# A four-layer block on one core: the forget and query products of the third layer's recurrence as a pair in seven products, with the attention levels of a head moved into the pair of the next head

### Which function is being tuned?

```python
def hgrn2(q, fz, v, lb, gain):
    qf = jax.nn.silu(q)
    f = lb + (1.0 - lb) * jax.nn.sigmoid(fz)
    logf = jnp.log(jnp.maximum(f, TINY))
    k = (1.0 - lb) * jax.nn.sigmoid(-fz)
    ...
    def step(S, inp):                      # one chunk of 64 tokens
        qt, kt, gt, vt = inp
        b = jnp.cumsum(gt, axis=2)
        o_inter = jnp.einsum('bhtk,bhkv->bhtv', qt * jnp.exp(b), S)
        rel = b[:, :, :, None, :] - b[:, :, None, :, :]
        att = jnp.einsum('bhtk,bhsk,bhtsk->bhts', qt, kt, jnp.exp(jnp.where(causal, rel, NEG_INF)))
        o = o_inter + jnp.einsum('bhts,bhsv->bhtv', att, vt)
        ...
    o = o * lax.rsqrt(jnp.mean(o * o, axis=-1, keepdims=True) + NORM_EPS)
    return o * gain

for layer in range(2):                     # the second block: layers 3 and 4
    h = rms_norm(x, norm_w[layer])
    if layer % 2 == 0:
        (a_q, a_f, a_i, a_g, ...) = jnp.split(h @ even_w_in[e], EVEN_SPLIT_AT, axis=-1)
        ya = hgrn2(a_q, a_f, a_i, lb_all[e], hgrn_norm_w[e]) * jax.nn.silu(a_g)
        yb = nsa(...) * jax.nn.silu(b_g)
        y = jnp.concatenate([ya, yb], axis=-1) @ even_w_out[e]
    ...
    x = x + y
return rms_norm(x, final_norm_w)
```

### What was edited?

A head's forget and query blocks become one pair of seven products (`fast_h`), for heads 1 to 15; head 0 keeps plain products, on tokens not yet scaled, and scales the two results. The levels of head i-1, its far keys and its product with the values stand between the products of head i's pair (after products 1 to 5), and those of head 15 between pieces of the next stage's products. The transposes of head i-1 stand in the middle of head i's gate product. The levels use three banks in place of four. VectorE's order in a head is written anew: output gate, masked copies between the sums of the pair, keys, queries, sums of logs, norm of head i-1, three combinations of the next head's weights, low decays, mix of head i-1. ScalarE's order follows.

Elsewhere: the norms take one function (`Abs_reciprocal_sqrt`) in place of `Ln` and `Exp`; at the start the squares are no longer interleaved with the tokens times the norm's weights (VectorE makes those now), the first weights load ahead of the large constants, and GpSimd raises the semaphores needed first before the others; the last norm multiplies a copy that already holds the weight, in five operations of VectorE, with five stores. In layer 4 the combinations for its second turn no longer wait for its first turn's products, since their scratch is free.

```diff
-        hgrn = Phase(HEADS, 4, [Load((4, 0, 1, 2)[n], tiles("w_hgrn", n), SLOT, n + 1) for n in range(4)])
+        hgrn = Phase(HEADS, 9, [Load((0, 1, 2, 4)[n], tiles("w_hgrn", n), SLOT, 6 + n) for n in range(4)], (3,))
...
+        fast_h = Fast(hgrn, ((0, 1, None),), 8, 48, True)
...
+        fast_h.spare, fast_h.spare_slots = [wides[2][:, 0:HALF_SLOT], wides[2][:, HALF_SLOT:SLOT], lower(3)], (3, 3, 3)
...
+        sums_h = [sums_in(mix_flat[:, 16 * T:32 * T], 8)[:, f] for f in range(4)]
...
+        fq, far_part = prob[:, :, 0:T], w6[:, 1, 1, 0:P]
...
+            fill(even1, even1.loads[0], 0, True)
...
-                    pe.wait_ge(lv_used, after(8 * i + max(pos - 3, 0)))
-                    dst = bank[LEVEL_BANKS[pos % 4]][:, 0:T]
+            kk, qs = w9[:, 0, :], w9[:, 1, :]
+
+            def levels(j, positions):
+
+                for pos in positions:
+                    lv = LEVEL_ORDER[pos]
+                    if pos == 0:
+                        pe.wait_ge(w_low, after(j + 1))
+                    if pos == 5:
+                        pe.wait_ge(w_high, after(8 * j + 8))
+                    pe.wait_ge(lv_used, after(8 * j + max(pos - 2, 0)))
+                    dst = bank[LEVEL_BANKS[pos % 3]][:, 0:T]
...
-                pe.wait_ge(hg_used, after(i))
-                product(hgrn, i, 1, bank[1], h_from=2 * KT)
-                pe.wait_ge(hf_in, after(i + 1))
-                values(hgrn, i, 2, bank[0])
-                pe.wait_ge(hq_used, after(i + 1))
-                product(hgrn, i, 3, bank[1], 0, 4)
-                pe.wait_ge(w_low, after(i + 1))
-                for pos, lv in enumerate(LEVEL_ORDER[0:5]):
-                    level(pos, lv)
-                product(hgrn, i, 3, bank[1], 4, 7)
-                pe.wait_ge(w_high, after(8 * i + 8))
-                for pos in range(5, 8):
-                    level(pos, LEVEL_ORDER[pos])
-                pe.wait_ge(h_mixed, after(i))
+            def far_keys(j):
+
+                pe.wait_ge(h_mixed, after(j))
                 pe.matmul(bank[4][:, 0:P], wide_b[:, 7, 0:P], wide_b[:, 7, P:T], start=True, stop=True)\
                     .then_inc(att_far, 1)
-                product(hgrn, i, 3, bank[1], 7, 9)
-                pe.wait_ge(lv_used, after(8 * i + 8))
-                pe.wait_ge(att_ready, after(i + 1))
-                pe.wait_ge(hv_ready, after(i + 1))
+
+            def attend(j):
+
+                pe.wait_ge(lv_used, after(8 * j + 8))
+                pe.wait_ge(att_ready, after(j + 1))
+                pe.wait_ge(hv_ready, after(j + 1))
                 pe.matmul(bank[5][:, 0:P], small[:, 0:P], vN[:, 0:P], start=True, stop=True)
                 pe.matmul(bank[5][:, P:T], small[:, P:T], vN[:, P:T], start=True, stop=False)
-                pe.matmul(bank[5][:, P:T], near[:, 0:P], vN[:, 0:P], start=False, stop=True).then_inc(ho_ready, 1)
-                product(hgrn, i, 3, bank[1], 9, KT)
-                pe.wait_ge(hv_ready, after(i + 1))
-                if last:
-                    product(cmp_in, 0, 0, bank[0])
-                else:
-                    product(hgrn, i + 1, 0, bank[0])
-                pe.wait_ge(ho_norm, after(i + 1))
+                pe.matmul(bank[5][:, P:T], far_part, vN[:, 0:P], start=False, stop=True).then_inc(ho_ready, 1)
+
+            def turn_output(j):
+
+                pe.wait_ge(ho_norm, after(j + 1))
                 for tt in range(2):
                     mm = pe.transpose(bank[4][:, tt * P:(tt + 1) * P], w6[:, 0, 0, tt * P:(tt + 1) * P], ident)
                 mm.then_inc(ht_ready, 1)
 
-            wait_load(pe, hgrn, 0, 0)
-            unscaled(lambda k: tile(hgrn, 0, k), bank[0][:, 0:T], raw_last, 2 * KT, lambda: norm_pair(1))
-            with pe.Fori(0, HEADS - 1) as i:
+            def head(i, first):
+
+                f_pair = fast_h.number(i, 0)
+                if first:
+                    wait_load(pe, hgrn, 0, 0)
+                    unscaled(lambda k: tile(hgrn, 0, k), bank[0][:, 0:T], raw_last, 2 * KT, lambda: norm_pair(1))
+                    wait_load(pe, hgrn, 0, 1)
+                    for k in range(KT):
+                        mm = pe.matmul(bank[1][:, 0:T], tile(hgrn, 1, k), raw_last[:, k, :], start=k == 0,
+                                       stop=k == KT - 1)
+                    mm.then_inc(used, 6)
+                    pe.wait_ge(h_ready, after(3 * KT))
+                else:
+                    j = i - 1
+                    pe.wait_ge(hv_ready, after(i))
+                    block_products(fast_h, i, 0, of_h, sums_h, 48, None, ((hg_used, after(i)),),
+                                   ((1, lambda: levels(j, (0, 1, 2))), (2, lambda: levels(j, (3, 4))),
+                                    (3, lambda: levels(j, (5, 6))), (4, lambda: (levels(j, (7,)), far_keys(j))),
+                                    (5, lambda: attend(j))))
+                pe.wait_ge(first_read, after(2 * f_pair + 2))
+                values(hgrn, i, 2, bank[0])
+                pe.wait_ge(later_read, after(5 * f_pair + 5))
+                product(hgrn, i, 3, bank[1], 0, 8)
+                if not first:
+                    turn_output(i - 1)
+                product(hgrn, i, 3, bank[1], 8, KT)
+
+            head(0, True)
+            with pe.Fori(1, HEADS) as i:
                 head(i, False)
-            head(HEADS - 1, True)
...
+            last = HEADS - 1
+            pe.wait_ge(hv_ready, after(HEADS))
+            product(cmp_in, 0, 0, bank[0], 0, 4)
+            levels(last, (0, 1, 2))
+            product(cmp_in, 0, 0, bank[0], 4, 8)
+            levels(last, (3, 4, 5))
+            product(cmp_in, 0, 0, bank[0], 8, 12)
+            levels(last, (6, 7))
+            far_keys(last)
+            product(cmp_in, 0, 0, bank[0], 12, KT)
             pe.wait_ge(hg_used, after(HEADS))
-            product(cmp_in, 0, 1, bank[1])
+            product(cmp_in, 0, 1, bank[1], 0, 4)
+            attend(last)
+            product(cmp_in, 0, 1, bank[1], 4, KT)
+            turn_output(last)
...
-                st.mark(s.activation(unused[:, :], ccol("eps"), ACT.Ln))
+                st.mark(s.activation(unused[:, :], ccol("ones", 0, 1), ACT.Abs_reciprocal_sqrt))
                 st.settle()
                 s.wait_ge(sum_ready, after(n + 1))
-                st.mark(s.activation(rstd[:, :], bank[7][:, 0:T], ACT.Ln, bias=ccol("eps"), scale=1.0 / D))
-                st.settle()
-                s.activation(rstd[:, :], rstd[:, :], ACT.Exp, scale=-0.5).then_inc(rms_guess, 1)
+                s.activation(rstd[:, :], bank[7][:, 0:T], ACT.Abs_reciprocal_sqrt, bias=ccol("eps"), scale=1.0 / D)\
+                    .then_inc(rms_guess, 1)
...
             for c in range(4):
                 s.wait_ge(x_in[c], 16)
                 s.activation(mix[:, 4 * c:4 * c + 4, :], x[:, 4 * c:4 * c + 4, :], ACT.Square).then_inc(squares, 1)
-                for k in range(4 * c, 4 * c + 4):
-                    keep_raw(x[:, k, :], pcol("g_even", k, 1), raw[:, k, :])
-            s.wait_ge(con_in, 16)
+            s.wait_ge(ones_in, 16)
             norm(0)
...
             block_reads(fast2, 4, 0, 8, 1, g_both, raw_last, pcol("g_final"))
             norm_pair()
 
-            with s.Fori(0, HEADS) as i:
-                st.enter(i, 4)
+            def gate_of(j):
+
+                s.wait_ge(used, done(hgrn, j, 9))
+                s.wait_ge(hq_used, after(j + 1))
+                s.activation(gate[:, :], bank[1][:, 0:T], ACT.Tanh, scale=0.5).then_inc(hg_tanh, 1)
+
+            def keep_far(j):
+
+                s.wait_ge(att_far, after(j + 1))
+                s.activation(far_part, bank[4][:, 0:P], ACT.Copy).then_inc(att_ready, 1)
+
+            def squares_of(j):
+
+                s.wait_ge(ho_ready, after(j + 1))
+                for tt in range(2):
+                    st.mark(s.activation(w6[:, 1, 0, tt * P:(tt + 1) * P], bank[5][:, tt * P:(tt + 1) * P], ACT.Square,
+                                         accum_out=stat[:, 0, tt, 0:1]))
+
+            def log_of():
+
+                st.settle()
+                st.mark(s.activation(stat[:, 1, :, 0], stat[:, 0, :, 0], ACT.Ln, bias=ccol("eps"), scale=1.0 / P))
+
+            def guess_of():
+
+                st.settle()
+                s.activation(stat[:, 2, :, 0], stat[:, 1, :, 0], ACT.Exp, scale=-0.5).then_inc(ho_guess, 1)
+
+            def head(i, first):
+
+                st.enter(0 if first else i - 1, 1 if first else 4)
+                f_pair = fast_h.number(i, 0)
+                if not first:
+                    first_reads(fast_h, i, 0, fq, None, lambda: keep_far(i - 1))
+                    squares_of(i - 1)
                 s.wait_ge(hf_in, after(i + 1))
                 s.activation(w2[:, 1, :], w2[:, 0, :], ACT.Exp, scale=-1.0).then_inc(hf_exp, 1)
+                s.wait_ge(later_read, after(5 * f_pair + 5))
+                s.wait_ge(hg_used, after(i))
```

(224 more changed lines are left out.)

87 lines of the change are left out of this document (31 added, 56 removed).

### What did one profiled run look like?

How to read it: one execution, slowest core, us unless ns; L and a number is a source line. 1 busy time by engine, 2 the same in 40 slices (tenths; PEclk the granted TensorE clock), 3 DMA queues, 4 the chain that set the end, 5 groups by cost and what they waited for, 6 DMA issues and landing times.

```text
span 2705.0 us, 52730 instructions
## 1 busy us (share of the span) xinstructions
PE 2667.6 (99%) x20004; PEld 2512.4 (93%) x20004; DVE 1581.2 (58%) x3479; ACT 605.1 (22%) x1399; POOL 280.6 (10%) x473
## 2 busy tenths in 40 slices
PE   8999999999999999999999999999999999999997
PEld 6888889989999999899999999999999999999997
DVE  6666666565555556544444442555555565778855
ACT  3121221120011012333333330122211012334401
POOL 0111010010010000222222220111210000000000
PEclk9999999999999999999999999999999999999999
DMA  6344333444444444333333325333333444444542
GB/s 241 133 147 140 132 132 124 158 160 162 165 159 161 156 157 171 125 124 124 130 134 124 125 104 213 127 136 127 145 133 142 162 163 156 166 169 155 186 156 109
DMA packets 63739, 401.02 MB, mean 148 GB/s; under 512 B 6800, under 2 KB 13472, under 8 KB 17440
## 3 DMA queue, kind: packets, MB, share of 16 engines
q1 hardware_dynamic: 62976, 397.62, 41.1%
q0 software_dynamic: 672, 2.11, 0.5%
HBM read 397.60 MB, written 2.11 MB: 148 GB/s over the span
## 4 chain that ended last, share of the span: by engine, by line
PE 95%; DVE 3%; issue 1%; ACT 1%; DVEq 0%; POOLq 0%; ACTq 0%
PE psum L583 52%; PE psum L529 24%; PE psum L538 6%; PE psum L847 2%; PE psum L1008 1%; PE psum L657 1%; PE psum L756 1%; PE psum L664 1%; PE psum L1017 1%; PE psum L969 1%; PE psum L680 1%; PE psum L690 1%; PE psum L911 1%; PE psum L558 1%; PE psum L967 0%
## 5 line engine op out<-in xcount | busy, mean ns | idle before, releaser
L529 PE MATMUL psum<-h,ring 128*128 128x256 f32 x3008 | 675.7, 380 | 0.5 <-DVE h L1531 0.5
L529 PEld LDWEIGHTS psum<-h,ring 128*128 128x128 f32 x3008 | 560.7, 190 | 84.5 <-issue 13.5
L583 PE MATMUL psum<-h,ring 128*128 128x128 f32 x3664 | 438.4, 276 | 4.8 <-DVE prob L2267 4.1
L583 PEld LDWEIGHTS psum<-h,ring 128*128 128x128 f32 x3664 | 424.0, 193 | 6.0 <-DVE prob L2267 4.5
L583 PE MATMUL psum<-mix,ring 128*128 128x128 f32 x3514 | 420.5, 276 | 0.4
L583 PEld LDWEIGHTS psum<-mix,ring 128*128 128x128 f32 x3514 | 405.5, 192 | 2.7 <-DVE near L1606 1.4
L1613 DVE TENSOR_TENSOR near<-psum,near 128x128 f32<-128x128 f32 x113 | 32.9, 292 | 351.9 <-PE psum L583 351.9
L538 PEld LDWEIGHTS psum<-ring,h 128*128 128x128 f32 x1536 | 175.3, 192 | 1.2
L538 PE MATMUL psum<-ring,h 128*128 128x128 f32 x1536 | 175.4, 275 | 0.0
L1081 ACT ACTIVATE w<-psum 128x128 f32<-128x128 f32 x87 | 24.1, 277 | 542.3 <-PE psum L583 542.3
L1573 DVE TENSOR_TENSOR ring<-ring 128x1024 f32<-128x1024 f32 x113 | 139.4, 1234 | 0.0
(11 more groups left out here) (442 smaller groups left out, 3694.9 us busy)
## 6 DMA issues: line engine op xcount, KB each, us to landing
ring<-w_out SPq DMA_DIRECT2D x80, 1024.0 KB, 5.3
ring<-w_odd SPq DMA_DIRECT2D x64, 1024.0 KB, 5.0
ring<-w_hgrn SPq DMA_DIRECT2D x64, 1024.0 KB, 4.9
ring<-w_even SPq DMA_DIRECT2D x48, 1024.0 KB, 4.9
ring<-w_nsa SPq DMA_DIRECT2D x48, 1024.0 KB, 6.2
ring<-w_rg SPq DMA_DIRECT2D x40, 1024.0 KB, 5.8
ring<-w_cmp_in SPq DMA_DIRECT2D x8, 1024.0 KB, 4.9
ring<-w_rgg SPq DMA_DIRECT2D x10, 512.0 KB, 7.4
```

The costliest lines, as they stand in the source:

```text
L529: mm = pe.matmul(dst[:, 0:T], tile(ph, n, k), h[:, k, :], start=k == 0, stop=k == KT - 1)
L583: mm = pe.matmul(dst, stationary, moving, start=new and j == 0, stop=new and j == kh - 1, skip_group_check=not new)
```

### How long did it take before?

| what | value |
|---|---|
| median of three runs | 2706.68 us |
| the profiled execution | 2706.71 us, span 2705.0 us |
| TensorE (PE) busy | 2667.6 us, 99% |
| VectorE (DVE) busy | 1581.2 us, 58% |
| ScalarE (ACT) busy | 605.1 us, 22% |
| GpSimd (POOL) busy | 280.6 us, 10% |
| granted clock of TensorE | 9 tenths or more in all slices |
| recurrence, 1092 to 1610 us | PE 516.6, DVE 255.7, ACT 172.0, POOL 123.5 of 518 us |
| squares of the input (TensorE) | 12.59 to 22.12 us |
| last product ends, span ends | 2688.4 us, 2705.0 us |
| last norm's end: sixteen operations of VectorE | 6.4 us, from 2695.2 us |

### What happened to the run time?

Run time stayed within half a per cent, down by 0.33%.

| | before | after |
|---|---|---|
| median | 2707.32 us (7 runs) | 2698.32 us (7 runs) |
| ratio, 95% interval | | 0.9967 [0.9955, 0.9978] |
| span of the profiled execution | 2705.0 us | 2696.6 us |
| PE, DVE busy | 2667.6, 1581.2 us | 2645.9, 1700.1 us |

The account below looks back on a forecast made before the run. TensorE was taken to bound the recurrence, busy 516.6 of 518 us. The terms 7 - 3 + 6.5 + 3 + 3.5 summed to 17 us less, giving 2689 us, between 2675 and 2701 us.

Parts of the forecast that it names:

- the central term: Recurrence: TensorE waits for the low decays about 0.8 us in each head, 12 us in all, leaving 7 of 19 us.
- The pair saves 1.3 us a head: Recurrence: seven products take 12.5 us instead of 13.8 us, 1.3 us a head, 19 us over 15 heads.
- The low decays come 16.5 us behind the pair's end: Recurrence, each head: low decays ready after 16.5 us, or 17.5 if GpSimd slows VectorE; TensorE wants them at 16.0 us.
- The lower bound: Recurrence, each head: low decays done about 16.5 us behind the pair's end, without GpSimd's decays slowing VectorE.
- Head 0 costs another 3 us: Recurrence, head 0: sums, combinations and scaling all stand in VectorE's queue, costing another 3 us.
- The start saves 6.5 us: Kernel start: squares without interleaved copies and earlier semaphores shorten TensorE's first wait and ScalarE-paced squares, saving about 6.5 us.
- The wait of 4.1 us in layer 4 shrinks by 3 us: Layer 4: TensorE's wait of 4.1 us shrinks by about 3 us.
- The last norm saves 3.5 us: Last norm: saves a table load and 2 us of VectorE, about 3.5 us.

### Why was the forecast half wrong?

Forecast were 2689 us, a gain of 18 us; measured were 2698.3 us, a gain of 9.0 us. The direction was right and the time lies in the range of 2675 to 2701 us. The size was off by half, because the central term had the wrong sign: TensorE's wait for the low decays was put at 0.8 us a head, 12 us in all, and the trace shows 1.5 us in each of 14 heads and 3.6 us in the first pair, 24.5 us in all. That the time still lies in the range is in part luck: the parts of the change other than the pair brought 16.6 us where 13 were forecast, and with 13 the kernel would have ended near 2702 us (an estimate, 2698.3 + 3.6).

The main cause of the outcome: the pair of seven products costs 7.9 us instead of bringing a few. With all other parts of the change and the plain products left in the recurrence, the kernel takes 2690.45 us; with the pair it takes 2698.32 us. The pair does shorten TensorE's work, but in every head TensorE then waits for VectorE's low decays (keys and queries times the decays, which the attention levels from the second on multiply), 24.5 us in 15 heads. They are late by the sum of two things: the previous head's norm and three combinations of weights stand ahead of them in VectorE's queue, and GpSimd's high decays run beside them and stretch them. With GpSimd told to wait until the low decays are done, the kernel takes 2674.4 us, 16.0 us less than with plain products; with the combinations put behind the low decays, 2676.1 us. Of the 7.9 us, 6.4 lie in the recurrence and its edges (2.2 in the 14 later heads, 4.2 at the first pair and the edges), 1.2 behind it, and 0.3 at the start, where both kernels do the same.

Step by step:

- *The pair saves 1.3 us a head.* Right, a little low. The chain of a head is 32.84 us long before (from 1225.35 to 1619.41 us, 12 heads). In the kernel where GpSimd is held back and TensorE no longer waits it is 31.27 us (from one reciprocal of VectorE at 1194.18 us to the next at 1225.45 us). That is 1.57 us: 1.3 from the pair, and 0.27 from the product with the values (0.93 us for three pairs of matmuls before, 0.66 after), which no longer waits for the last masked copy.
- *The low decays come 16.5 us behind the pair's end, or 17.5 us where GpSimd slows VectorE; TensorE wants them at 16.0 us; it waits 0.8 us a head.* The chain was found and its bounds were right; the choice between them failed. In the trace the pair ends at 1195.67 us, and the low decays are done 17.4 us later, at 1213.08 us. TensorE had ended its product at about 1211.55 us. The lower bound supposed the durations of before, when GpSimd's products began after the low decays. The new order puts them at the same time, and the trace of before already showed what that costs: there VectorE's operations of 128 x 128 began 0.22 us apart alone and 0.41 us apart beside GpSimd's. In the changed kernel the first seven begin 0.46 to 0.50 us apart beside GpSimd's, and the eighth 0.20 us behind the seventh, when GpSimd has finished: 3.29 us. A head now takes 33.0 us (from 1195.70 to 1228.70 us), 1.73 us more than without the wait and 0.16 us more than before the change. The wait also stands one level too early: the first level reads keys and queries, which were done long before, and its four records, 0.45 us at their usual 0.11 us each, could run inside the wait (an estimate; no run tried it). With head 0, this term was to leave 4 us of gain and left a loss of 7.9 us.
- *Head 0 costs another 3 us.* Too low. The wait itself came out as forecast: the first pair waits 3.6 us for its low decays (0.8 + 3 us were expected), because VectorE scales all tokens, sums them and combines the weights first. But TensorE then comes back at half its clock, which was not in the sum:

```profile
1105.00:1112.67 7.67, 4.05 (x27) 3.60 (x26) 7.60 (x15) 1.49 (x3) 6.28 (x5) 0.99 0.40 137
1112.67:1113.89 1.22, 1.22 (x5) 1.22 (x6) 0.19 (x1) 0.00 (x0) 1.22 (x4) 0.50 0.00 0
1113.89:1115.60 1.71, 1.71 (x9) 1.71 (x9) 0.89 (x2) 0.00 (x0) 1.71 (x5) 0.50 0.00 0
1115.60:1117.62 2.02, 2.02 (x18) 2.02 (x18) 0.45 (x1) 0.00 (x0) 0.13 (x1) 0.91 0.00 0
```

  These are stretches of the changed kernel, by window: us, then the busy us of PE, PEld, DVE, ACT and POOL, the granted clock, the share of DMA and GB/s. The three pieces of TensorE behind the wait (first level, next two levels, second product) take 0.71, 0.89 and 1.79 us in a later head, also behind a wait, and 1.22, 1.71 and 2.02 us here: 1.6 us more. With GpSimd held back the wait is 3.6 us as well, but the lower clock lasts longer: in the timeline the second product takes 3.59 us there and 2.23 us here. The granted clock of 0.50 is the lower of the engine's two levels, 1.2 GHz. The Trainium skill says in "TensorE: Matmul & The Clock Gate", section "What's actually happening", that the array's clock is gated down unless the engine has been busy; the trace agrees, with 0.50 behind this wait of 3.6 us and 1.00 behind the waits of 1.5 us in the later heads.
- *Not in the sum: what stands behind the stage.* The pair's scratch took a slot of the ring, and the gates' weights moved into a slot that the next stage's compression weights want as well. Two loads of 1 MB then wait for the gates product instead of one, and the attention's weights queue behind them. From the end of the gates product to the first piece behind the next pair TensorE takes 23.1 us (1673.59 to 1696.70), and 21.9 us with the plain products left in (1666.78 to 1688.71): 1.2 us. In the changed kernel VectorE's wait for these weights reads (timeline, start us, us, idle before):

```profile
1673.61 0.81 SPq L500 DMA_DIRECT2D ring<-w_cmp  x2
...
1686.36 1.23 DVE L1626 TENSOR_TENSOR ring<-ring 128x1024 f32<-128x1024 f32 x1 [8.94 <-DMA ring<-w_nsa]
```

- *The start saves 6.5 us: TensorE's first wait gets shorter, and its squares of the input no longer run at ScalarE's pace.* It saved 4.3 to 4.7 us, all of it by the first of the two. TensorE starts 4.7 us earlier (7.87 against 12.59 us), but its squares still take 9.9 us for 6.9 us of work, and took 9.5 us before. ScalarE's pace was not the cause. The chain of the changed kernel has no wait within the squares:

```profile
1.80 4.84 DMA x<-xT
...
7.87 9.91 PE psum L573 x32
```

  ScalarE's last square is done at 12.61 us, when TensorE has begun only 11 of its 32 records. These records begin 0.43 us apart until about 13 us and 0.22 us apart from there on. The timeline shows ScalarE's last square, then TensorE in the windows from 10 to 12 us and from 14 to 16 us:

```profile
11.55 1.06 ACT L1187 ACTIVATE mix<-x 128x1024 f32<-128x1024 f32 x1 [0.35 <-DMA x<-xT]
...
9.71 2.77 PE L573 MATMUL psum<-mix,con 128*128 128x256 f32 x6
...
13.73 2.54 PE L573 MATMUL psum<-mix,con 128*128 128x256 f32 x11
```

  The kernel before did the same: 0.43 us apart from 12.59 to about 17.0 us, then 0.22 us, with at most 0.1 us lost to ScalarE's last square. Its windows from 14 to 16 us and from 18 to 20 us:

```profile
13.58 2.77 PE L568 MATMUL psum<-mix,con 128*128 128x256 f32 x6
...
17.66 2.54 PE L568 MATMUL psum<-mix,con 128*128 128x256 f32 x11
```

  So TensorE, which had done nothing until then, is slow for its first 4 to 5 us, and squares that come sooner one behind the other do not help. The factor of two is that of the lower clock in head 0; the profile's clock column reads 1.00 here, so that it is the clock is likely but not shown.
- *The wait of 4.1 us in layer 4 shrinks by 3 us.* It went altogether and gave 6.0 us (from layer 4's first product on scaled tokens to the gates of its second turn: 48.1 us before, 42.0 us after). VectorE's combinations had waited for a product although their scratch was free. When they wait no longer, the 4.1 us go, and so does what followed them: before, TensorE came back from this wait at the lower clock, and the first 160 records of the pair took 19.76 us; now they take 17.86 us. The first product of that pair and its stretch in the kernel before (busy times and clock as above), then the same product in the changed kernel:

```profile
2303.75 3.61 PE L583 MATMUL psum<-h,ring 128*128 128x128 f32 x16 [4.14 <-DVE prob L2267]
2303.75:2307.15 3.40, 3.40 (x16) 3.40 (x17) 1.40 (x2) 0.63 (x1) 0.00 (x0) 0.53 0.99 416
...
2299.20 1.95 PE L588 MATMUL psum<-h,ring 128*128 128x128 f32 x16
```

  A slice of the profile's page is 68 us long, so its 9 tenths of granted clock in every slice hide such a stretch. A long wait of TensorE has a second price, 1.9 us here and 1.6 us in head 0, and the forecast had neither.
- *The last norm saves 3.5 us.* It saved 2.1 us: the span ends 16.6 us behind the last product before and 14.4 us after. One load of a function table left the chain, but ScalarE now writes the weighted copy of the last block (0.40 us) ahead of the load that is left. VectorE's five operations take 4.7 us in place of 6.4 us, but the span now ends 4.2 us behind them, and 3.4 us before.
- *Not in the sum:* the other norms. Between the end of the squares and the sums ahead of layer 3 another 1.8 us came (1064.5 us before, 1062.7 us after), some of it at the entry of layer 2 and some as about 0.27 us in later turns of its loop (54.02 us before, 53.74 us with the plain products left in); where these come from was not looked into. At the entry of the recurrence the shorter norm is worth 1.7 us, but only with the plain products left in.

In sum, by the runs: the other parts saved 16.6 us instead of 13, and the pair cost 7.9 us where it was to save 4.

### What carries over to other kernels?

A product scheme that does less on TensorE pays only if the engine that prepares it has room at the right moment. Here VectorE was busy for 71% of the recurrence (366 of 518 us) and still late, since its new work stood in front of the one result that TensorE wanted next. Put first what is wanted first, and what is wanted a turn later behind it. When an order is changed, look again at what now runs side by side on VectorE and GpSimd: durations read from the old trace hold only for the old overlaps, and one wait that holds GpSimd back (23.9 us here) can be worth more than the new scheme itself (16.0 us over plain products). And before a stretch is put down to the engine that feeds it, look at how far apart its own records begin: the squares at the start were slow by themselves.

### What was not expected of the hardware?

Eight products of VectorE with both inputs in SBUF took 1.70 to 1.74 us alone and 3.29 us beside GpSimd's products, which took 3.36 us alone. In the changed kernel, beside VectorE's last combinations and then the low decays, GpSimd's took 5.34 us; with the combinations put behind the low decays they took 7.14 us beside all three, which stayed at 1.23 to 1.37 us. In these traces the engine with short operations pays for the other's long ones. The lines of the high decays, without overlap (GpSimd held back) and in the changed kernel (ns min/median/max):

```profile
L1531 POOL TENSOR_TENSOR wide_b<-wide_b,w x128: 442/456/463, 1112.7 to 1584.0; 128x128 f32<-128x128 f32 x128
```

```profile
L1530 POOL TENSOR_TENSOR wide_b<-wide_b,w x128: 446/500/1441, 1112.0 to 1606.6; 128x128 f32<-128x128 f32 x128
```

The Trainium skill says in "SBUF — State Buffer", section "Who interferes with whom", that a VectorE instruction with two inputs in SBUF contends with a GpSimd instruction that reads SBUF, through a shared port pair that it calls an exclusive lock. The trace agrees where long operations meet short ones: a GpSimd product of 0.46 us took up to 1.44 us in the changed kernel, about its own time and most of one combination of 1.23 us, and up to 3.27 us with the combinations behind the low decays. Where short ones meet, the measured price is less than taking turns would give: alone a product starts every 0.20 us on VectorE and every 0.42 us on GpSimd, and side by side both start every 0.46 us and not every 0.62 us.
